# Scale vector first with the bias added late, the second shift vector on GpSimd, and an up projection fed before its norm

## The chip, the cores and the metric

The kernel runs on the 8 cores of one Trainium2 chip. The time is that of the slowest core, from launch to the last store, in microseconds (us). The engines are TensorE (PE; its weight loads are PEld), VectorE (DVE), ScalarE (ACT), GpSimd (POOL) and SyncE (SP, which here only issues DMAs).

## The reference

One layer on x of 2048 tokens x 1024 channels, with one conditioning vector c. Six modulation vectors of 1024 numbers come from c and a 1024 x 6144 matrix:

```
mod = silu(c) @ w_ada + b_ada ; sh1, sc1, gt1, sh2, sc2, gt2 = split(mod, 6)
h = rms_norm(x, g_mix) * (1 + sc1) + sh1
q_lat, kv_lat, k_rope, glu_in, gate_a, gate_b = split(h @ w_in)        # 384, 256, 32, 1024, 1024, 1024
q = rms_norm(q_lat, g_q) @ w_uq ; k_nope, v = rms_norm(kv_lat, g_kv) @ w_ukv ; rope on q and k_rope
y_attn = causal attention(q, k, v) @ w_o_attn                           # 8 heads
y_conv = silu(layer_norm(depthwise conv of 31 taps(glu))) @ w_pw2
x = x + gt1 * ((sigmoid(gate_a) * y_attn + sigmoid(gate_b) * y_conv) @ w_out)
h = rms_norm(x, g_ffn) * (1 + sc2) + sh2
g, up = split(h @ w_gu) ; x = x + gt2 * ((silu(g) * up) @ w_down) ; out = rms_norm(x, g_final)
```

All in fp32.

## The kernel before

Tokens are cut into 16 blocks of 128. Each core owns two of them (slots of the order 0 and 8) and computes their output; the key and value latents of all 16 blocks are computed by every core. An fp32 matrix is split into a rounded high part and a low part (value minus high part), and a product is three matmul passes (high x high, high x low, low x high).

The program has three stages, `latents`, `attend` and `mix`, with a barrier between. In each stage the five engines run lists written out by hand, in order; semaphores tie them. So whatever stands behind a waiting instruction on its engine, or on its DMA queue, waits too.

**latents.** SP loads 8 tiles of w_ada for the shift sh1, w_lat (the latent columns of w_in), 8 tiles for the scale sc1, then x block by block into 3 buffers; behind x5 it loads w_uq and w_ukv. DVE multiplies each w_ada tile by its element of silu(c) and accumulates in `macc` (L546); PE sums the partitions (L414, `mod_sums`). a1 = (1 + sc1) * g_mix scales w_lat: ACT makes the high part, DVE the low part (L614). The shift enters as a bias row sh1 @ w_lat: ACT's products `bprod`, PE's sums L484. Block b then is: ACT rounds x (L324) and squares it (L329), POOL forms the low part (L254), DVE sums the squares over channel tiles (L597), PE runs 24 matmuls of 288 columns (L438; own blocks 24 of 384 too, L442), PE sums squares (L425), DVE reads out with norm and bias (L563). One and two blocks later the latents get their own statistics (ACT L338, L341), norm (DVE L575), rope (POOL) and are turned by PE transposes (L455, L457, for queries L460) into the bank `B_TURN + unit % 2`, from which ACT (L349) and DVE (L583, L586) take the high and low parts; a unit is the keys or the own queries of one block. The turn of a unit waits for the low part of two units ago. Last come the own queries (L474).

**attend.** PE expands values and keys (L924, L918), turns the queries (L990), then goes through 24 scores of 1024 keys (L951), each with an exponential on ACT (L820), transposes and the product with values. Rope rows of the keys come from DRAM in three loads of 34 rows x 16 KB (SP, L746). POOL forms gt1 and sc2 (L767, L769, L771) while scores run, from 256 KB tiles that SP loads (L753).

**mix.** PE streams jobs of 24 matmuls of 256 columns (L1389): glu, gates, convolution output, output projection ("out", 8 jobs, `mix_y`), up projection ("up", 44 jobs, `mix_h_h`), down (`mix_hid`). Each job's 512 KB of weights are loaded by SP (L1241), rounded by ACT (L1283) and split by POOL (L1267). sh2 and gt2 are formed here by DVE from 512 KB tiles (L1480, loads L1248). Ahead of up: x1's root mean square, then multiply, shift and split of the 8 rows of h2 (L1598).

## Time and profile before

| | |
|---|---|
| median of 3 runs | 682.57 us (677.17 to 684.12) |
| profiled execution | 675.8 us, span of its slowest core 674.0 us |
| spans of the cores | 663.0 to 674.0 us |
| TensorE busy | 585.8 us, 87% of the span |
| VectorE, ScalarE, GpSimd busy | 370.7, 358.8, 404.3 us |
| latents, attend, mix | to about 144 us, 147 to 325 us, from 326 us |
| moved by DMA | 99.67 MB, 148 GB/s in the mean |

A row of the timeline has start and duration in us, engine, line and operation, and in brackets how long the engine was idle before it and what ended that. Lines are those of the program before.

### The profile page before, as it was taken

To read this page: it belongs to the slowest core of one execution; us is meant where nothing else is said; L and a number is where in the kernel's file an instruction comes from. 1 tells how busy PE (TensorE), PEld (TensorE's weight loads), DVE (VectorE), ACT (ScalarE), POOL (GpSimd) and SP (SyncE) were. 2 spreads that over 40 slices of the span, in tenths; PEclk is the share of its full clock that TensorE was granted. 3 is DMA by queue.
4 is the path that set the end of the run, shared out by engine and by line. 5 is a ranking of instruction groups with operands and counts; after the bars stand their busy time and mean duration, and the time that the engine had idled before them with its cause. 6 is when DMAs were issued, how large, how long until landed. Compare 5 with 4: busy or idle time off the path is not lost.

```text
span 674.0 us, 10830 instructions; the slowest of 8 cores (663.0 to 674.0 us)
## 1 busy us (share of the span) xinstructions
PE 585.8 (87%) x4074; PEld 546.1 (81%) x4074; DVE 370.7 (55%) x680; ACT 358.8 (53%) x630; POOL 404.3 (60%) x282
## 2 busy tenths in 40 slices
PE   0348989989888899887899999986999999999993
PEld 0338988878677677776799999975999999999993
DVE  2658896955778878865299984836122222110003
ACT  3348776744665656778444436536444444434431
POOL 0004784510078778225497885857689999877871
PEclk9986989989998999997699999987999999999998
DMA  7982843001233332300466752398376756565611
GB/s 206 276 281 72 257 134 101 2 20 53 76 89 100 96 108 81 139 1 1 160 214 212 261 186 94 100 292 295 104 244 216 252 186 192 177 179 165 175 53 62
DMA packets 34404, 99.67 MB, mean 148 GB/s; under 512 B 3904, under 2 KB 4928, under 8 KB 33856
## 3 DMA queue, kind: packets, MB, share of 16 engines
q1 hardware_dynamic: 32432, 95.22, 45.6%
q10 hardware_dynamic: 1920, 3.76, 1.7%
q8 instruction: 32, 0.52, 0.3%
q14 instruction: 20, 0.16, 0.1%
HBM read 97.33 MB, written 1.64 MB: 147 GB/s over the span
## 4 chain that ended last, share of the span: by engine, by line
PE 35%; DVE 11%; DMA 2%; ACT 1%; issue 1%; DVEq 0%; SPq 0%; ACTq 0%
PE ps L1389 34%; DVE ps L1520 7%; PE ps L1375 1%; DMA kept_rest_raw<-in_w_out 1%; DMA kept_rest_raw<-in_w_glu 1%; DVE kept_attn_attn L1525 1%; DVE mix_final_final L1640 0%; DVE mix_macc_macc L1480 0%; DVE kept_a L1527 0%; DVE mix_gate L1603 0%; ACT kept_rest_wt L1283 0%; DVE ps L1516 0%; DVE mix_nrm L1635 0%; DVE mix_nrm L1592 0%; DVE mix_h_h L1598 0%
## 5 line engine op out<-in xcount | busy, mean ns | idle before, releaser
L1267 POOL TENSOR_TENSOR kept_ring_wt<-kept_rest_raw,kept_ring_wt 128x1024 fp32r<-128x1024 f32 (+1 forms) x47 | 111.3, 2369 | 37.1 <-ACT kept_ring_wt L1283 37.1
L1389 PE MATMUL ps<-mix_h_h,kept_ring_wt 128*128 128x256 f32 x792 | 97.6, 283 | 6.5 <-DVE mix_h_h L1598 6.5
L1389 PEld LDWEIGHTS ps<-mix_h_h,kept_ring_wt 128*128 128x128 f32 x792 | 96.2, 191 | 7.1 <-issue 6.2
L1283 ACT ACTIVATE kept_ring_wt<-kept_rest_raw 128x1024 fp32r<-128x1024 f32 (+1 forms) x47 | 49.0, 1042 | 78.0 <-PE ps L1389 64.3
L1267 POOL TENSOR_TENSOR kept_ring_wt<-kept_ring_raw,kept_ring_wt 128x1024 fp32r<-128x1024 f32 (+1 forms) x32 | 77.3, 2418 | 17.3 <-ACT kept_ring_wt L1283 17.2
L254 POOL TENSOR_TENSOR latents_xs<-latents_xraw,latents_xs 128x1024 fp32r<-128x1024 f32 x16 | 38.5, 2407 | 76.6 <-ACT latents_xs L324 76.5
L1620 DVE TENSOR_TENSOR ps<-ps,mix_over_act_out 128x256 f32<-128x256 f32 x22 | 9.5, 432 | 98.9 <-PE ps L1389 94.1
L438 PE MATMUL ps<-latents_wlat,latents_xs 128*128 128x288 f32 x384 | 61.1, 312 | 1.8 <-DVE latents_wlat L614 1.8
L1389 PE MATMUL ps<-kept_own_h,kept_ring_wt 128*128 128x256 f32 (+1 forms) x432 | 58.6, 297 | 1.8 <-PEq L735 1.8
L1389 PEld LDWEIGHTS ps<-kept_own_h,kept_ring_wt 128*128 128x128 f32 x432 | 57.9, 193 | 2.2 <-issue 2.2
L438 PEld LDWEIGHTS ps<-latents_wlat,latents_xs 128*128 128x128 f32 x384 | 57.0, 201 | 2.0 <-issue 1.8
L1283 ACT ACTIVATE kept_ring_wt<-kept_ring_raw 128x1024 fp32r<-128x1024 f32 (+1 forms) x32 | 33.4, 1047 | 44.0 <-PE ps L1389 39.8
L1267 POOL TENSOR_TENSOR kept_rest_wt<-kept_rest_raw,kept_rest_wt 128x1024 fp32r<-128x1024 f32 (+1 forms) x17 | 43.2, 2540 | 11.0 <-ACT kept_rest_wt L1283 11.0
L1389 PE MATMUL ps<-mix_hid_hid,kept_ring_wt 128*128 128x256 f32 x396 | 49.3, 282 | 0.0
L1389 PEld LDWEIGHTS ps<-mix_hid_hid,kept_ring_wt 128*128 128x128 f32 x396 | 47.7, 188 | 0.3
L1520 DVE SCALAR_TENSOR_TENSOR ps<-mix_u,kept_wdw,ps 128x256 f32<-128x256 f32 x116 | 45.8, 475 | 0.0
L951 PE MATMUL ps<-attend_key_key,kept_qry 98*128 98x512 f32 x144 | 41.9, 421 | 2.5 <-ACT attend_prob_prob L820 2.5
L820 ACT ACTIVATE attend_prob_prob<-ps,attend_small_ntop 128x1024 f32<-128x1024 f32 x24 | 26.8, 1116 | 23.8 <-DVE attend_small_ntop L1049 23.8
L975 PEld LDWEIGHTS ps<-attend_pt_pt,kept_val_val 128*128 128x128 f32 x192 | 28.2, 206 | 13.0 <-DVE attend_pt_pt L1016 11.2
L975 PE MATMUL ps<-attend_pt_pt,kept_val_val 128*128 128x256 f32 x192 | 30.9, 307 | 8.0 <-DVE attend_pt_pt L1016 8.0
L769 POOL TENSOR_TENSOR attend_ada_wada<-attend_ada_wada,kept_c_act 128x512 f32<-128x512 f32 x28 | 29.3, 1047 | 13.5 <-DMA attend_ada_wada<-in_w_ada 13.5
L771 POOL TENSOR_TENSOR attend_ada_macc<-attend_ada_macc,attend_ada_wada 128x512 f32<-128x512 f32 x28 | 35.9, 1281 | 2.2
(223 smaller groups left out, 1245.8 us busy)
## 6 DMA issues: line engine op xcount, KB each, us to landing
kept_rest_raw<-in_w_gu SPq DMA_DIRECT2D x26, 512.0 KB, 4.7
kept_ring_raw<-in_w_gu SPq DMA_DIRECT2D x18, 512.0 KB, 4.8
latents_keys_wada<-in_w_ada SPq DMA_DIRECT2D x16, 512.0 KB, 8.0
latents_xraw<-in_x SPq DMA_DIRECT2D x16, 512.0 KB, 4.1
attend_ada_wada<-in_w_ada SPq DMA_DIRECT2D x32, 256.0 KB, 2.8
mix_wada_wada<-in_w_ada SPq DMA_DIRECT2D x16, 512.0 KB, 7.1
kept_rest_raw<-in_w_gate SPq DMA_DIRECT2D x10, 512.0 KB, 4.6
kept_rest_raw<-in_w_down SPq DMA_DIRECT2D x9, 512.0 KB, 4.6
```

What stands on the lines that cost most here:

```text
L254: pool.tensor_tensor(xs[:, b % XBUFS, 1], xraw[:, b % XBUFS], xs[:, b % XBUFS, 0].bitcast(F32), ALU.subtract)\
L438: ins = pe.matmul(ps[:, B_KV + b % 2, 0:LATW], xs[:, b % XBUFS, m, f, :], wlat[:, s, f, QL:], start=(f == 0 and s == m == 0), stop=(f == D ...
L769: pool.tensor_tensor(src, src, scale, ALU.mult).then_inc(ada_step, 1)
L771: pool.tensor_tensor(macc[:, q % 2, :], macc[:, q % 2, :], src, ALU.add).then_inc(ada_step, 1)
L820: act.activation(prob[:, g % 3, :], ps[:, b:b + 2, :].rearrange("p a t -> p (a t)"), ACT.Exp, bias=ntop[:, n:n + 1], scale=SCALE, accum_ou ...
L951: ins = pe.matmul(out, k.qry[0:KROWS, h, m, s, :], key[0:KROWS, h % KBUFS, n, c * BANK:(c + 1) * BANK], start=(m == n == 0), stop=(m == 1 ...
L975: ins = pe.matmul(ps[:, B_OUT, 0:2 * P], val[:, h // 2, place + 4 * c + j, h % 2, :], pt[:, c, j].rearrange("p a t -> p (a t)"), start=(be ...
L1267: pool.tensor_tensor(wt[j % WT][:, 1, 0:tiles], raw[j % RAW][:, 0:tiles], wt[j % WT][:, 0, 0:tiles].bitcast(F32), ALU.subtract).then_inc(w ...
L1283: act.activation(wt[j % WT][:, 0, 0:tiles], raw[j % RAW][:, 0:tiles], ACT.Copy).then_inc(w_hi, 1)
L1389: ins = pe.matmul(out_, wt[j % WT][:, s, f], moving(n, m), start=(first and n == 0 and s == m == 0), stop=(last and n == len(tiles) - 1 an ...
L1520: ins = dve.scalar_tensor_tensor(dst, src, scale, acc, ALU.mult, ALU.add)
L1620: dve.tensor_tensor(staged(t), ps[:, bank_of("up", 2 * t + 1), 0:TOK], act_out[:, t % 2, 0:TOK], ALU.mult).then_inc(dve_taken, 1)
```

## The change

In `latents` the scale is formed first, and w_lat is scaled at once. The shift's products go between the blocks (`MODS`), its sums behind block 7, and the bias sums behind block 8 (`EARLY`). Blocks 0 to 7 are read out without the bias, kept, and shifted later (`shift`). Their statistics, norm, rope and turns follow in batches by the table `POST`. In `attend` POOL forms sh2 first, while values are expanded; the rope-key loads move from SP's queue to ACT's; the queries are turned in the middle of the values. In `mix` the sh2 products go; h2 is x1 * a2 without the norm, with sh2 as two more columns; the up results are multiplied by the norm and get the bias from that column.

```diff
-    PARTS = (SH1, SC1)
+    PARTS = (SC1, SH1)
+    acc2 = ps[:, B_TURN:B_TURN + 2, :].rearrange("p a t -> p (a t)")
-    UP_BLOCK = 9
+    UP_BLOCK = 12
+    POST = (9, 9, 9, 10, 10, 10, 11, 11, 11, 12, 12, 12, 13, 14, 15, 16)
+    posts = [[b for b in range(BLOCKS) if POST[b] == i] for i in range(BLOCKS + 3)]
+    MODS = (1, 1, 1, 1, 1, 1, 2)
...
                 for n in range(DT):
                     load_ada(n)
+                load_x(0)
                 for i in range(DT // 2):
...
-                    if b == 5:
+                    if b == 10:
                         sp.wait_ge(mod_step, 2 * DT)
                         sp.wait_ge(bias_done, DT)
...
-                    if 1 <= b <= BLOCKS:
-                        for unit in units_of[b - 1]:
+                    for i in posts[b]:
+                        for unit in units_of[i]:
                             lat_stats(unit)
-                    if b >= 3:
-                        for unit in units_of[b - 3]:
+                    for i in posts[b - 2] if b >= 2 else ():
+                        for unit in units_of[i]:
                             turn_high(unit)
...
+                    if b == EARLY - 1:
+                        mod_sums(1)
                     if b + 1 < BLOCKS:
                         sum_squares(b + 1)
+                    if b == EARLY:
+                        bias_sums()
                     if b == BLOCKS:
                         own_queries()
-                    if b >= 2:
-                        for unit in units_of[b - 2]:
+                    for i in posts[b - 1] if b else ():
+                        for unit in units_of[i]:
                             turn(unit)
...
+                def shift(unit):
+                    kind, i = UNITS[unit]
+                    at, bank, width = (row(i), B_BIAS + 1, LATW) if kind == "kv" else (qlat[:, i, :], B_BIAS, QL)
+                    dve.wait_ge(taken, unit + 1)
+                    dve.tensor_tensor(at, ps[:, bank, 0:width], at, ALU.add).then_inc(biased, 1)
...
-    PARTS, HALF, ADA_RING = (GT1, SC2), D // 2, 2
-    M_STEPS = {6: 0, 12: 1, 18: 2, 19: 3}
+    PARTS, HALF, ADA_RING, FIRST_RING = (SH2, GT1, SC2), D // 2, 2, 4
+    M_STEPS = {0: 0, 1: 1, 7: 2, 12: 3, 18: 4, 19: 5}
...
-                sp.wait_ge(qr_step, 8)
-                for i in range(KBUFS):
-                    sp.dma_start(key[NOPE:KROWS, i].bitcast(F32), k.kr_dram).then_inc(rope_loaded[i], 16)
...
-    PARTS = (SH2, GT2)
+    PARTS = (GT2,)
...
+                        act.activation(h2[:, i, 0, 0:TOK], x1[:, i, :], ACT.Identity, scale=k.a2[:, i:i + 1])\
+                            .then_inc(h2_hi, 1)
...
+                        ins = product(j, ps[:, b, 0:SHIFT.stop], range(DT), lambda f, m: h2[:, f, m, 0:SHIFT.stop],
+                                      wait=None if i else h2_lo)
...
+                    dve.tensor_tensor(odd[:, 0:TOK], odd[:, 0:TOK], nrm[:, :], ALU.mult).then_inc(up_scaled, 1)
...
+                    dve.scalar_tensor_tensor(staged(t), odd[:, 0:TOK], ubias[:, 2 * t + 1:2 * t + 2],
+                                             act_out[:, t % 2, 0:TOK], ALU.add, ALU.mult).then_inc(dve_taken, 1)
```

PE in `latents` before, around block 9: `latents_wlat` and `latents_xs` are the operands of a block, the rows from `kept_ident` the turn of one unit.

```order
L438 MATMUL ps<-latents_wlat,latents_xs 128x288 [waits latents_lat_done,latents_x_lo]
L438 MATMUL ps<-latents_wlat,latents_xs 128x288 x23
L425 MATMUL ps<-kept_ones,latents_xsq 128x1 [waits latents_std_done,latents_x_red]
L455 MATMUL ps<-kept_ident,latents_lat 128x128 [waits latents_rope_step,latents_turn_lo,latents_lat_normed]
L455 MATMUL ps<-kept_ident,latents_lat 128x128
L457 MATMUL ps<-kept_ident,latents_ropet 32x128
```

The same engine after, around block 11:

```order
L461 MATMUL ps<-latents_wlat,latents_xs 128x288 [waits latents_taken,latents_x_lo]
L461 MATMUL ps<-latents_wlat,latents_xs 128x288 x23
L448 MATMUL ps<-kept_ones,latents_xsq 128x1 [waits latents_std_done,latents_x_red]
L478 MATMUL ps<-kept_ident,latents_early_lat 128x128 [waits latents_rope_step,latents_turn_lo,latents_lat_normed]
L478 MATMUL ps<-kept_ident,latents_early_lat 128x128
L480 MATMUL ps<-kept_ident,latents_ropet 32x128
L478 MATMUL ps<-kept_ident,latents_early_lat 128x128 [waits latents_rope_step,latents_turn_lo,latents_lat_normed]
L478 MATMUL ps<-kept_ident,latents_early_lat 128x128
L480 MATMUL ps<-kept_ident,latents_ropet 32x128
L478 MATMUL ps<-kept_ident,latents_early_lat 128x128 [waits latents_rope_step,latents_turn_lo,latents_lat_normed]
L478 MATMUL ps<-kept_ident,latents_early_lat 128x128
L480 MATMUL ps<-kept_ident,latents_ropet 32x128
```

One unit between two blocks has become three (four where an own block is among them), none of them with a change in its waits.

SP's queue in `latents` before, from the last w_ada tiles on:

```order
L208 DMA latents_keys_wada<-in_w_ada 128x2x512 [waits latents_mod_step] x8
L216 DMA latents_xraw<-in_x 128x1024 [waits latents_rows_stored]
L216 DMA latents_xraw<-in_x 128x1024 x2
L216 DMA latents_xraw<-in_x 128x1024 [waits latents_x_lo,latents_x_sq] x3
L235 DMA latents_later_uq_raw<-in_w_uq 128x2304 [waits latents_wl_lo,latents_wl_hi,latents_bias_done,latents_mod_step]
L236 DMA latents_later_ukv_raw<-in_w_ukv 128x2048
L216 DMA latents_xraw<-in_x 128x1024 [waits latents_x_lo,latents_x_sq] x10
```

And after, its last rows:

```order
L234 DMA latents_xraw<-in_x 128x1024 [waits latents_x_lo,latents_x_sq]
L226 DMA latents_keys_wada<-in_w_ada 128x2x512 [waits latents_mod_step] x3
L234 DMA latents_xraw<-in_x 128x1024 [waits latents_x_lo,latents_x_sq] x3
L258 DMA latents_later_uq_raw<-in_w_uq 128x2304 [waits latents_wl_lo,latents_wl_hi,latents_bias_done,latents_mod_step]
L259 DMA latents_later_ukv_raw<-in_w_ukv 128x2048
L234 DMA latents_xraw<-in_x 128x1024 [waits latents_x_lo,latents_x_sq] x5
```

The two weight loads stood behind x5 and now stand behind x10; they wait for the same semaphores, and five blocks of x are behind them.

PE in `attend` after, around the third score (`attend_first_macc` holds the products of sh2); before, the score rows (L951) followed each other here without the rows from `attend_first_macc`:

```order
L1029 MATMUL ps<-attend_key_key,kept_qry 128x512 [waits attend_aux_lo]
L1029 MATMUL ps<-attend_key_key,kept_qry 128x512 x2
L1007 MATMUL ps<-kept_ones,attend_first_macc 128x1 [waits attend_ada_step,attend_aux_lo]
L1007 MATMUL ps<-kept_ones,attend_first_macc 128x1 x3
L1029 MATMUL ps<-attend_key_key,kept_qry 128x512 [waits attend_aux_lo,attend_exp_done]
L1029 MATMUL ps<-attend_key_key,kept_qry 128x512 x2
```

The sums of the second half of sh2 stand ahead of the third score.

## Rows read from the trace of the kernel before

**Rows 1.** The page: busy times, and GpSimd's adds (busy, mean ns | idle before).

```profile
PE 585.8 (87%) x4074; PEld 546.1 (81%) x4074; DVE 370.7 (55%) x680; ACT 358.8 (53%) x630; POOL 404.3 (60%) x282
...
L771 POOL TENSOR_TENSOR attend_ada_macc<-attend_ada_macc,attend_ada_wada 128x512 f32<-128x512 f32 x28 | 35.9, 1281 | 2.2
```

**Rows 2.** Waits of PE: line, what it waited for, total us, times, longest.

```profile
PE ps L414 <- DVE latents_macc_macc L546: 34.4, 2, 25.8
```

**Rows 3.** Timeline, 0 to 60 us: start, us, engine, line [idle before <- releaser].

```profile
24.42 1.28 DVE L546 SCALAR_TENSOR_TENSOR latents_macc_macc<-latents_keys_wada,kept_c_act,latents_macc_macc 128x1024 f32<-128x1024 f32 x1 [3.80 <-DMA latents_keys_wada<-in_w_ada]
...
38.05 0.94 PEld L484 LDWEIGHTS ps<-latents_early_bprod,kept_ones 128*128 128x128 f32 x4 [0.33 <-ACT latents_early_bprod L312]
...
39.18 0.94 PEld L484 LDWEIGHTS ps<-latents_early_bprod,kept_ones 128*128 128x128 f32 x4 [0.19 <-ACT latents_early_bprod L312]
...
49.11 3.57 PE L414 MATMUL ps<-kept_ones,latents_macc_macc 128*128 128x1 f32 x16 [8.53 <-DVE latents_macc_macc L546]
...
57.12 1.06 PE L438 MATMUL ps<-latents_wlat,latents_xs 128*128 128x288 f32 x3 [1.77 <-DVE latents_wlat L614]
```

**Rows 4.** Timeline, 75 to 144 us, and one row of the windows (clock behind the engines).

```profile
76.01 0.40 ACT L338 ACTIVATE latents_free_junk<-latents_lat 128x256 f32<-128x256 f32 x1
...
76.73 0.36 ACT L349 ACTIVATE kept_latn<-ps 128x256 fp32r<-128x256 f32 x1
...
78.72 0.50 DVE L563 SCALAR_TENSOR_TENSOR latents_lat<-ps,latents_rstd,latents_free_bias 128x288 f32<-128x288 f32 x1
...
79.22 1.97 DVE L597 TENSOR_REDUCE latents_xsq<-latents_sq 128x128 f32<-128x1024 f32 x1
...
88.47 4.88 PE L438 MATMUL ps<-latents_wlat,latents_xs 128*128 128x288 f32 x24
...
105.19 3.44 PE L438 MATMUL ps<-latents_wlat,latents_xs 128*128 128x288 f32 x24
...
113.53 0.38 PE L425 MATMUL ps<-kept_ones,latents_xsq 128*128 128x1 f32 x2 [1.21 <-DVE latents_xsq L597]
...
136.79 6.51 PE L474 MATMUL ps<-latents_later_uq,latents_keys_qlt 128*128 128x384 f32 x36
...
143.68 0.27 PE L457 MATMUL ps<-kept_ident,latents_ropet 128*32 128x128 f32 x1
...
88.00:91.00 3.00, 3.00 (x15) 2.94 (x16) 3.00 (x6) 2.69 (x6) 2.42 (x6) 0.55 0.56 168
```

**Rows 5.** DMA issues of the first 150 us (count, KB each, median us to landing); ACT at launch.

```profile
latents_xraw<-in_x SPq DMA_DIRECT2D x16, 512.0 KB, 4.1
...
latents_later_uq_raw<-in_w_uq SPq DMA_DIRECT2D x1, 1152.0 KB, 7.8
...
13.37 3.62 ACT L301 ACTIVATE latents_rows_key_hi<-latents_rows_key_raw 2x4096 fp32r<-2x4096 f32 x1 [8.43 <-DMA latents_rows_qry_raw<-in_qry_rows]
```

**Rows 6.** Timeline, 146 to 188 us, and one row of the windows.

```profile
146.66 23.47 PE L924 MATMUL ps<-kept_uv,kept_latn 128*128 128x512 f32 x96 [2.71 <-PEq L196]
...
170.16 43.77 SPq L753 DMA_DIRECT2D attend_ada_wada<-in_w_ada  x13
...
183.11 1.03 PE L951 MATMUL ps<-attend_key_key,kept_qry 98*128 98x512 f32 x3 [2.52 <-ACT attend_prob_prob L820]
...
185.02 1.04 POOL L767 TENSOR_TENSOR attend_ada_macc<-attend_ada_wada,kept_c_act 128x512 f32<-128x512 f32 x1 [44.63 <-DMA attend_ada_wada<-in_w_ada]
...
187.31 1.12 ACT L820 ACTIVATE attend_prob_prob<-ps,attend_small_ntop 128x1024 f32<-128x1024 f32 x1 [3.62 <-DVE attend_small_ntop L1049]
...
155.00:160.00 5.00, 5.00 (x24) 4.13 (x23) 2.37 (x4) 2.39 (x4) 0.00 (x0) 1.00 0.12 52
```

**Rows 7.** Timeline of PE in the last stage.

```profile
429.75 5.98 PE L1389 MATMUL ps<-mix_y,kept_ring_wt 128*128 128x256 f32 x48
...
468.43 0.98 PE L1389 MATMUL ps<-mix_h_h,kept_ring_wt 128*128 128x256 f32 x3 [5.79 <-DVE mix_h_h L1598]
...
596.01 4.17 PE L1389 MATMUL ps<-mix_hid_hid,kept_ring_wt 128*128 128x256 f32 x34
```

More of the change, by code:

```diff
@@ L57 @@
 LATW = KVL + ROPE
+EARLY, SLOTTED = 8, 11
+ROWW = SLOTS * 2 * SEQ // P
 WLAT = QL + LATW
@@ L113, in latents @@
     xs = sb("xs", [P, XBUFS, 2, DT, P], F32R)
-    rows = Places(nc, "latents_rows", wlat_at, sb.at)
-    mask_rows = [(rows(f"{n}_raw", [SLOTS, 2 * SEQ]), rows(f"{n}_hi", [SLOTS, 2 * SEQ], F32R)) for n in ("key", "qry")]
+    late = [Places(nc, f"latents_late{i}", k.h_at + (2 * i + 1) * SEQ * 2, k.h_at + (2 * i + 2) * SEQ * 2) for i in range(3)]
+    ang, turns = late[0]("ang", [P, BLOCKS * ROPE]), late[0]("turns", [P, BLOCKS * ROPE])
+    sh1b = late[1]("sh1b", [P, DT, P])
+    mask_rows = [(late[2](f"{n}_raw", [P, ROWW]), late[2](f"{n}_hi", [P, ROWW], F32R)) for n in ("key", "qry")]
     sq = sb("sq", [P, 2, DT, P])
@@ L172, in latents, with row @@
     squared = [units_of[b][-1] + 1 for b in range(BLOCKS)]
+    def row(b):
+        return early[:, b] if b < SLOTTED else lat[:, b % 3]
     with ExitStack() as ctx:
@@ L279, in _ @@
                 x_low(1)
-                for b in range(BLOCKS + 1):
-                    if b + 2 < BLOCKS:
-                        x_low(b + 2)
-                    if b:
-                        rope(b - 1)
+                for i in range(BLOCKS + 1):
+                    if i + 2 < BLOCKS:
+                        x_low(i + 2)
+                    for b in posts[i]:
+                        rope(b)
             @block.scalar
@@ L454, in turn @@
                         for f in range(KT):
-                            pe.transpose(ps[:, bank, f * P:(f + 1) * P], lat[:, i % 3, f * P:(f + 1) * P],
+                            pe.transpose(ps[:, bank, f * P:(f + 1) * P], row(i)[:, f * P:(f + 1) * P],
                                          k.ident[:, :])
@@ L624, in _ @@
                         reduce_squares(b + 1)
-                    if 1 <= b <= BLOCKS:
-                        for unit in units_of[b - 1]:
+                    for _ in range(MODS[b] if b < len(MODS) else 0):
+                        product(mods)
+                        mods += 1
+                    for i in posts[b]:
+                        for unit in units_of[i]:
+                            if i < EARLY:
+                                shift(unit)
+                    for i in posts[b]:
+                        for unit in units_of[i]:
                             normalize(unit)
-                    if b >= 3:
-                        for unit in units_of[b - 3]:
+                    for i in posts[b - 2] if b >= 2 else ():
+                        for unit in units_of[i]:
                             turn_low(unit)
@@ L928, in expand @@
                         for i in range(HALF // P):
-                            ins = pe.matmul(bank[:, i:i + 1], macc[:, p % 2, i * P:(i + 1) * P], k.ones[:, 0:1], start=True,
+                            ins = pe.matmul(bank[:, i:i + 1], ada_sum(p)[:, i * P:(i + 1) * P], k.ones[:, 0:1], start=True,
                                             stop=True)
@@ L982, in products @@
                     ins.then_inc(pv_done, 1)
-                for what in first[:BLOCKS]:
+                for what in first[:MIDDLE]:
                     expand(what)
@@ L991, in _ @@
                     ins.then_inc(qt_done, 1)
-                for what in first[BLOCKS:]:
+                for what in first[MIDDLE:]:
                     expand(what)
@@ L1222, in two @@
             return ap.rearrange("p (s t) -> p s t", s=SLOTS)
+        shift2 = k.mod[:, SH2 * DT:(SH2 + 1) * DT].unsqueeze(2).broadcast_to([P, DT, 2])
         with nc.Block() as block:
```

340 lines of the change are left out of this document (192 added, 148 removed).

## The prediction, made before the changed kernel was run

> **What bounds the kernel now.** I read the busy shares first: TensorE (PE) works 585.8 of 674.0 us, so a change pays only where PE waits, or where it issues less [rows 1]. The list of what PE waits for names the places: 34.4 us for the products of the modulation vectors on VectorE (DVE), line L414, 25.8 of it at launch [rows 2]; and 5.8 us ahead of the up projection [rows 7]. The diff touches both. Nothing in the list stands at the start of `attend` that the change could remove; there it can only add. So I worked the three stages one by one, each as a timeline of PE and of the engine it would wait for.
>
> **Latents, the head.** Before: the shift's last product starts at 24.42; the scale's sums run at 49.11 for 3.57, and PE's first latent matmul is at 57.12, when DVE has the first low part of the weights [rows 3]. After: the scale is first, so its last product ends at 25.7, sums take 3.6 and a1 is ready near 30. x0 is loaded ahead of w_lat, which puts w_lat's last load near 35.5; the low half follows at 37.9 and block 0, whose last matmuls wait for it, ends near 39. The 8 products of the shift now stand in DVE's iterations 0 to 6. DVE per block: the read-out and reciprocal 0.50 (78.72 to 79.22), the row sum 1.97, a product 1.28, issue 0.2: 3.95 together against PE's 3.44 [rows 3, 4]. From block 1 at 43.8 that gives block 7 at 68.1, mod sums 1.8, and block 8, which also forms queries and takes 7.4, from 73.9 to 81.3. The bias sums now are 16 wide fp32 matmuls behind block 8. A pair of such (four weight loads of two passes each) came every 1.13 us before, from 38.05 to 39.18 [rows 3]; 8 pairs are 9.1: 90.7. Before, block 8 was over near 104.8, since the sum of squares of block 11, two blocks of 3.44 and a wait of 1.21 later, is at 113.53 [rows 4]. **14 us ahead** here, with 7 to 18 as bounds (pairs at half clock, products hidden).
>
> **Latents, x11.** The loads of w_uq and w_ukv wait for the bias sums, which used to end before block 0 and now end at 90.7; they stand on SP's queue ahead of x11 to x15. 1152 + 1024 + 512 KB at 230 GB/s or so (the first took 7.8 us to landing, behind nothing but itself and x5, an x 4.1 [rows 5]; 11.8 for all) puts x11 in at about 102.5. On ScalarE (ACT) the rounding of x11 comes in iteration 9 ahead of the statistics of blocks 0 to 2, which hold up everything. ACT: 1.9 for the two passes over x11, 4 units at 0.72 (76.01 to 76.73 [rows 4]) gives 107.4; DVE's 4 units and the row sum give the sum of squares of block 11 at about 111. Before it was at 113.53 [rows 4]. So 2.5 of the 14 are left. Bounds: 105 (landing at once) to 115.
>
> **Latents, the turns.** This is the largest term. PE's transposes use two banks: the turn of a unit waits until ACT and DVE have emptied the one of two units ago. Before, one unit stands per block, and they are one or two blocks behind; PE's row of block 9 follows its predecessor without a wait, 3.44 us long [rows 4]. Now 3 or 4 units follow each other on PE in iterations 10 to 13, with the next block's matmuls queued behind. ACT's and DVE's part of the same units is written one iteration later, and there behind ACT's rounding and squares of x (1.9) and up to 4 units of statistics (2.9). So the third turn waits for the next iteration of ACT, PE stands, and the work that overlapped runs in series. A cycle is then, for iteration 11: standard deviation 0.2, x 1.9, statistics 2.9, rounding and rest of a unit 0.42 + 0.54, remaining turns 0.8, block 3.44, sum of squares 0.3 = 10.5. In the same way 9.7 (3 units), 8.7, 7.6 (no x any more, w_uq rounding instead) and 3.9 for block 15, then 7.2 for the own queries (6.51 [rows 4]) and turns: 47.6 from the sum of squares of 11 to the end. Before it was 143.95 - 113.53 = 30.4. **17.2 more.** With 2.5 ahead this ends 14.7 behind. To that: 1 for the w_uq/w_ukv rounding, moved from iteration 9 to 12, that now trails the last block; and the clock. A block after a 2.02 us wait took 4.88 instead of 3.44, with a granted clock of 0.55 in 88 to 91 [rows 4]. Four cycles with gaps of 4 to 6 us: 4 x 1.5 = 6. Latents: **+22**, bounds +15 (no clock loss, cheap sums) to +30.
>
> **Attend.** The products of SH2 (16 on GpSimd, POOL) have to be over before scores 2. POOL was idle 44.63 us there, until 185.02 [rows 6]; a multiply takes 1.04 there and an add 1.28 [rows 1, 6], 2.38 a pair with issue. With data at hand from 3.5 us after the stage's start (146.66, 2.7 behind the last transpose [rows 4, 6]): 2 x 1.04 + 14 x 2.38 = 35.4, done at +38.9. Scores 2 ran at 183.11, +36.45; the second exponential came 4.2 later at 187.31, +40.65 [rows 6]. So: +38.9 + 0.2 + 4.2 = +43.3, **2.7 us later** as the floor. But the loads aren't alone: the rope keys (3 x 544 KB, 34 rows of 16 KB) now start on ACT's queue at the same time as SP's loads of w_ada. Before, these loads moved only 52 GB/s at a DMA share of 0.12 in 155 to 160: two of 16 engines [rows 6]. Every 256 KB load has rows on these two as well. If an engine takes turns at each row, a load's 8 rows wait for 8 rows of 16 KB, some 4.7 us a load instead of 2.4, until the 51 key rows of an engine are gone at about +35 (before, the first load of w_ada behind the keys, issued at 170.16, was in at 185.02, +38 [rows 6]); then 7 to 8 remaining products at 2.38 end near +52.3, and the second exponential is 16 us late. If it takes turns in larger pieces, 21. What speaks for taking turns: at launch ACT waited 8.43 us, until 13.37, for 2 rows of 16 KB on its queue beside SP's 512 KB loads [rows 5]. Against: there the long rows were the ones that suffered; the short rows of w_ada might be served first. I take **+16**, bounds +2.7 and +21. The Trainium skill (DMA: Bandwidth & Descriptors, Queues, rings and completion order) says that an engine goes round-robin between the queues it has work for and drains a packet of several descriptors before it switches; by that rule the larger pieces hold, and the stage would be 21 late, the sum 710. Its section "Why a DMA increments its semaphore by 16 and not by 1" has a transfer run on the largest count up to 16 that divides its rows, 2 for 34 rows; the share of 0.12 agrees. The transposes of the queries in mid values, and ACT's key loads ahead of its read-outs, cost nothing beyond an issue of 0.3 each.
>
> **Mix.** Eight products at 1.28 (DVE), their 512 KB loads, mod sums of 1.84 and the chain norm, multiply, shift, split ahead of up 0 go. Before: the output projection starts at 429.75; up begins at 468.43 after a wait of 5.79, and its last matmul is followed by down at 596.01 [rows 7]. After: 8 jobs of 24 matmuls and a row sum at 3.05 = 24.4, to 454.1; the last h2 column is split within 1.5 us, under up 0, which needs it 2.5 in. Then 44 up jobs at 0.1178 x 24 = 2.83, 124.2, plus 2 columns in 256, 0.9: 579.3 against 596.01. DVE's new work per pair of up jobs (two copies, two multiplies 0.43 each, one 0.5, the split) is about 2.5 of 5.66 and hides; if it didn't, PE's banks would wait. **-16**, bounds -12 (a late weight at the start of up) to -17. Nothing after it changes but the last modulation sums.
>
> **The sum.** +22 + 16 - 16 = +22. Against the profiled execution (675.8, span 674.0) 698, against the median of 682.57: **704.5 us**. That execution lies 6.8 under the median, inside the runs' 677 to 684. A measurement of this kernel tells 1% from no change, 675.7 to 689.4.
>
> **The rivals.** B: SP's short loads aren't held up by the key rows; attend costs 2.7: +22 + 2.7 - 16 = +9, 691.5 (684 to 698). For it: the keys fill two engines only. F: x11 doesn't stall (it lands early, or ACT has slack): latents +13, sum +13, some 695. For it: the 2.7 MB might move at the 300 GB/s at which other stretches ran. C, faster: PE isn't held at the turns. The place is iterations 10 to 13; the price 17.2 + 6 + the x11 term. It decides whether ACT has the first unit's bank emptied before PE asks for the third, which needs ACT to be a block ahead. Then latents end 5 early, attend +3, mix -16: 664.6 (655 to 675). Against it: the order of both programs is fixed, and ACT's iteration b waits for the sum of squares of b, which PE issues just ahead of the turns. D: the up stage doesn't keep its stream (DVE or weights late by a few us), or loads of keys hold longer: 717. That the change doesn't do what it says: the order shows it does.
>
> **How the numbers follow.** The forecast 0.45, B 0.17, F 0.12, C 0.15, D 0.11. The predicted time is the forecast's. The range of 682 to 718 leaves out C and the far half of D. Faster by over 1%: C, 0.15. Within 1%: the low ends of B and F, 0.1. Slower: 0.75.
>
> **What the changed profile would show.** Head: the first latent matmul near 33 instead of 57, block 8 over near 81. x11: ACT waiting for x11's DMA some 10 us in iteration 9. Turns: PE waits of 4 to 7 us at L478, four of them, clock 0.5 to 0.6 behind each, and the stage ending near 166. Attend: POOL waiting for `attend_first_wada` at each load up to 35 us in, PE's L1007 then waiting some 14 us. Mix: no wait at L1389 <- mix_h_h over 1 us, up in 125 us. Wrong if L478 has no waits over 1 us, or if the loads keep a 2.4 us pace beside the keys.

## The result: 5.7% slower, 723.8 us against 683.35

| | before | after |
|---|---|---|
| median | 683.35 us (677.17 to 685.26, 4 runs) | 723.8 us (718.4 to 734.98, 4 runs) |
| ratio | | 1.0568, 95% interval 1.0329 to 1.0807 |
| span of the profiled execution | 674.0 us (core 0) | 716.6 us (core 3) |

The granted clock below is the share of its full speed that TensorE was given; in some executions the cores of one die have a lower one and take some per cent longer (two of the four of the changed kernel), the ratio leaves these out and so isn't 723.8 by 683.35, and on the second chip below, where cores 0 to 3 did so every time, stages are means over cores 4 to 7.

The forecast was 704.5, slower, with a range to 718. The direction was right and the size was not: 40 us instead of 22. To see where, I took from PE's timeline of each core where a stage begins and ends. Means over the 8 cores, in us:

| | before | after | difference | forecast |
|---|---|---|---|---|
| last transpose of latents | 143.3 | 165.5 | +22.2 | +22 |
| start of attend (first value matmul) | 145.9 | 170.1 | +24.2 | (in it) |
| length of attend, to the first glu matmul | 177.7 | 209.2 | +31.5 | +16 |
| glu to the output projection | 102.8 | 102.4 | -0.4 | 0 |
| output projection, with the wait ahead of up | 36.5 | 25.5 | -11.0 | -16 with the next row |
| up projection | 127.9 | 125.1 | -2.8 | |
| down, to PE's last matmul | 69.0 | 69.1 | 0 | 0 |

From the start of attend on they add up to +41.4. Two of the three terms fit; **attend took twice its term**.

### The profile after

PE's waits name the new ones (core 3, the slowest; line, what it waited for, total us, times, longest). The head's wait is one instead of two; the turns (L478), the sum of squares (L448) and the second sum of sh2 (L1007) are new against [rows 2].

```profile
PE ps L440 <- DVE latents_macc_macc L574: 25.0, 1, 25.0
...
PE ps L1007 <- DVE kept_mod L1106: 21.1, 2, 20.4
...
PE ps L448 <- DVE latents_xsq L641: 14.1, 4, 10.5
...
PE ps L478 <- DVE latents_lat L619: 10.9, 3, 4.8
...
PE ps L478 <- DVE latents_free_qlat L619: 8.3, 1, 8.3
```

PE in `latents`. First latent matmul at 31.04 (57.12 in [rows 3]), bias sums behind block 8, then the gaps: 10.54 for block 11's sum of squares, 8.33, 4.85, 3.40 and 2.67 at the third turns. Blocks behind a gap take 4.5 to 5.0 instead of 3.44.

```profile
31.04 1.06 PE L461 MATMUL ps<-latents_wlat,latents_xs 128*128 128x288 f32 x3 [2.46 <-DVE latents_wlat L656]
...
78.29 9.29 PE L509 MATMUL ps<-latents_keys_wraw,latents_late_sh1b 128*128 128x384 f32 x32
...
105.78 0.58 PE L448 MATMUL ps<-kept_ones,latents_xsq 128*128 128x1 f32 x2 [10.54 <-DVE latents_xsq L641]
...
116.08 0.66 PE L478 MATMUL ps<-kept_ident,latents_early_lat 128*128 128x128 f32 x2 [8.33 <-DVE latents_free_qlat L619]
...
117.24 4.84 PE L461 MATMUL ps<-latents_wlat,latents_xs 128*128 128x288 f32 x24
...
127.76 0.66 PE L478 MATMUL ps<-kept_ident,latents_early_lat 128*128 128x128 f32 x2 [4.85 <-DVE latents_lat L619]
...
136.99 0.41 PE L478 MATMUL ps<-kept_ident,latents_early_lat 128*128 128x128 f32 x2 [3.40 <-DVE latents_lat L619]
...
146.27 0.41 PE L478 MATMUL ps<-kept_ident,latents_lat 128*128 128x128 f32 x2 [2.67 <-DVE latents_lat L619]
...
155.29 6.50 PE L497 MATMUL ps<-latents_later_uq,latents_keys_qlt 128*128 128x384 f32 x36
...
167.07 14.08 PE L1002 MATMUL ps<-kept_uv,kept_latn 128*128 128x512 f32 x48 [4.63 <-PEq L214]
```

ACT there: 9.39 us for x11, then x and the statistics of three batches, and only at 114.72 the first part of the turned bank for which PE has waited since 107.75.

```profile
97.81 1.06 ACT L341 ACTIVATE latents_xs<-latents_xraw 128x1024 fp32r<-128x1024 f32 x1 [9.39 <-DMA latents_xraw<-in_x]
...
99.72 0.40 ACT L355 ACTIVATE latents_free_junk<-latents_early_lat 128x256 f32<-128x256 f32 x1
...
108.46 1.04 ACT L341 ACTIVATE latents_xs<-latents_xraw 128x1024 fp32r<-128x1024 f32 x1
...
114.72 0.36 ACT L366 ACTIVATE kept_latn<-ps 128x256 fp32r<-128x256 f32 x1
```

GpSimd in `attend` (the stage starts at 167.07). From the fifth load on it waits for each of w_ada's up to the tenth; products come 5.9 to 6.5 us apart up to 208.55, and from 212.39 on every 2.33. The second half of sh2 ends at 228.79, +61.7.

```profile
183.56 1.04 POOL L839 TENSOR_TENSOR attend_first_wada<-attend_first_wada,kept_c_act 128x512 f32<-128x512 f32 x1 [3.66 <-DMA attend_first_wada<-in_w_ada]
...
189.67 1.04 POOL L839 TENSOR_TENSOR attend_first_wada<-attend_first_wada,kept_c_act 128x512 f32<-128x512 f32 x1 [3.71 <-DMA attend_first_wada<-in_w_ada]
...
196.10 1.04 POOL L839 TENSOR_TENSOR attend_first_wada<-attend_first_wada,kept_c_act 128x512 f32<-128x512 f32 x1 [4.02 <-DMA attend_first_wada<-in_w_ada]
...
202.03 1.04 POOL L839 TENSOR_TENSOR attend_first_wada<-attend_first_wada,kept_c_act 128x512 f32<-128x512 f32 x1 [3.54 <-DMA attend_first_wada<-in_w_ada]
...
208.55 1.04 POOL L837 TENSOR_TENSOR attend_first_macc<-attend_first_wada,kept_c_act 128x512 f32<-128x512 f32 x1 [4.13 <-DMA attend_first_wada<-in_w_ada]
...
212.39 1.04 POOL L839 TENSOR_TENSOR attend_first_wada<-attend_first_wada,kept_c_act 128x512 f32<-128x512 f32 x1 [2.81 <-DMA attend_first_wada<-in_w_ada]
...
227.53 1.26 POOL L841 TENSOR_TENSOR attend_first_macc<-attend_first_macc,attend_first_wada 128x512 f32<-128x512 f32 x1
```

Who waited for that: ACT ahead of its first exponential, PE ahead of its second sum; the second exponential is at 235.43, +68.4, against +40.65 in [rows 6]. ACT waits because the buffers of sh2's tiles lie where the exponentials are written: the first two exponentials wait for the 14th and the 16th product. The row of PE's sum names DVE, but the add that it needs, L841 on GpSimd, ended at 228.79, just ahead of it.

```profile
224.19 1.28 ACT L894 ACT_TABLE_LOAD   x1 [20.79 <-POOL attend_first_macc L841]
...
235.43 1.11 ACT L894 ACTIVATE attend_prob_prob<-ps,attend_small_ntop 128x1024 f32<-128x1024 f32 x1 [4.39 <-DVE attend_small_ntop L1127]
```

```profile
228.93 1.84 PE L1007 MATMUL ps<-kept_ones,attend_first_macc 128*128 128x1 f32 x8 [20.45 <-DVE kept_mod L1106]
```

And the windows (length, PE busy, then granted clock, DMA share, GB/s): PE stands in 215 to 225, at 0.50, and on this core the clock is 0.71 in 230 to 290.

```profile
215.00:225.00 10.00, 0.00 (x0) 0.50 0.47 132
...
230.00:260.00 30.00, 28.45 (x123) 0.71 0.32 98
...
260.00:290.00 30.00, 27.69 (x133) 0.71 0.32 97
```

On core 0 the same stretch of the stage had 0.89 and 1.00.

```profile
234.00:264.00 30.00, 26.88 (x136) 0.89 0.34 98
...
264.00:294.00 30.00, 26.07 (x156) 1.00 0.34 97
```

The last stage, against [rows 7]: output projection from 487.96, up at 513.49 without a wait, down at 638.54. That is 25.5 + 125.1, where core 0 of before took 38.7 + 127.6.

```profile
487.96 5.97 PE L1466 MATMUL ps<-mix_y,kept_ring_wt 128*128 128x256 f32 x48
...
513.49 3.23 PE L1466 MATMUL ps<-mix_h_h,kept_ring_wt 128*128 128x258 f32 x24
```

```profile
638.54 5.81 PE L1466 MATMUL ps<-mix_hid_hid,kept_ring_wt 128*128 128x256 f32 x48
```

### The profile page after: what moved, and what is told of

Its sections match the earlier page's. It is cut to its first block and busy times, and to the rows that moved or that the text cites. A ratio compares the mean times of both kernels' runs of the same rounds, so it can differ in the third digit from the quotient of the medians.

```text
span 716.6 us, 10971 instructions; the slowest of 8 cores (703.3 to 716.6 us)
## 1 busy us (share of the span) xinstructions
PE 604.4 (84%) x4074; PEld 563.5 (79%) x4074; DVE 402.5 (56%) x767; ACT 352.5 (49%) x625; POOL 432.9 (60%) x308
## 5 line engine op out<-in xcount | busy, mean ns | idle before, releaser
L1347 POOL TENSOR_TENSOR kept_ring_wt<-kept_rest_raw,kept_ring_wt 128x1024 fp32r<-128x1024 f32 (+1 forms) x47 | 113.2, 2413 | 29.2 <-ACT kept_ring_wt L1363 29.2
L1466 PE MATMUL ps<-mix_h_h,kept_ring_wt 128*128 128x258 f32 x792 | 95.7, 280 | 0.0
L461 PE MATMUL ps<-latents_wlat,latents_xs 128*128 128x288 f32 x384 | 63.6, 320 | 2.5 <-DVE latents_wlat L656 2.5
L461 PEld LDWEIGHTS ps<-latents_wlat,latents_xs 128*128 128x128 f32 x384 | 59.5, 210 | 2.8 <-issue 2.5
L1029 PE MATMUL ps<-attend_key_key,kept_qry 98*128 98x512 f32 x144 | 49.3, 480 | 0.0
L1347 POOL TENSOR_TENSOR kept_rest_wt<-kept_rest_raw,kept_rest_wt 128x1024 fp32r<-128x1024 f32 (+1 forms) x17 | 41.0, 2414 | 8.8 <-ACT kept_rest_wt L1363 8.8
L1115 DVE TENSOR_REDUCE attend_small_top<-ps 128x1 f32<-128x1024 f32 x24 | 29.3, 1220 | 28.3 <-PE ps L1029 28.3
L1053 PEld LDWEIGHTS ps<-attend_pt_pt,kept_val_val 128*128 128x128 f32 x192 | 31.5, 232 | 12.8 <-DVE attend_pt_pt L1094 10.9
L1053 PE MATMUL ps<-attend_pt_pt,kept_val_val 128*128 128x256 f32 x192 | 33.3, 326 | 8.4 <-DVE attend_pt_pt L1094 8.4
L841 POOL TENSOR_TENSOR attend_ada_macc<-attend_ada_macc,attend_ada_wada 128x512 f32<-128x512 f32 x28 | 35.9, 1282 | 2.2
L868 ACT ACTIVATE attend_pt_pt<-ps 128x512 fp32r<-128x512 f32 x48 | 26.7, 596 | 19.2 <-PE ps L1040 18.5
```

The source lines that it names most:

```text
L461: ins = pe.matmul(ps[:, B_KV + b % 2, 0:LATW], xs[:, b % XBUFS, m, f, :], wlat[:, s, f, QL:], start=(f == 0 and s == m == 0), stop=(f == D ...
L841: pool.tensor_tensor(ada_sum(q), ada_sum(q), src, ALU.add).then_inc(ada_step, 1)
L868: act.activation(pt[:, c, :, 0, :], bank.rearrange("p (j t) -> p j t", t=P), ACT.Copy)\
L1029: ins = pe.matmul(out, k.qry[0:KROWS, h, m, s, :], key[0:KROWS, h % KBUFS, n, c * BANK:(c + 1) * BANK], start=(m == n == 0), stop=(m == 1 ...
L1053: ins = pe.matmul(ps[:, B_OUT, 0:2 * P], val[:, h // 2, place + 4 * c + j, h % 2, :], pt[:, c, j].rearrange("p a t -> p (a t)"), start=(be ...
L1115: dve.reduce_max(top[:, g:g + 1], ps[:, b:b + 2, :].rearrange("p a t -> p (a t)"), AX_X)\
```

## The experiments

They ran in four lots: experiments 1 to 4 and, later, 10 on one chip, 5 to 7 on a second, 8 and 9 on a third. The kernel before took 695.0, 696.6, 700.8 and 677.8 us there. So times are set against the kernel before of the same lot. Stages are set against runs of the same chip where one has the stage unchanged. The kernel before has stages from the chip of the result above and from the second one alone; where they stand in for another chip the text says so. The changed kernel as a whole ran only on the chip of the result and on the second one, so experiments 1 to 4 are read by their stages.

### 1. Key loads as 32 and 2 rows

```diff
-                    act.dma_start(key[NOPE:KROWS, i].bitcast(F32), k.kr_dram).then_inc(rope_loaded[i], 16)
+                    act.dma_start(key[NOPE:NOPE + ROPE, i].bitcast(F32), k.kr_dram[0:ROPE]).then_inc(rope_loaded[i], 16)
+                    act.dma_start(key[NOPE + ROPE:KROWS, i].bitcast(F32), k.kr_dram[ROPE:]).then_inc(rope_loaded[i], 16)
```

> The changed kernel, with each of the three rope-key loads issued as 32 rows and 2 rows instead of 34, so that the 32 rows can be spread over more DMA engines. Theory (the sh2 products are late because every w_ada load has rows on the two DMA engines that the 34-row key loads fill): the loads land every 2.4 us or faster, GpSimd's last product ends about 39 us after the stage starts instead of 61.7, the second exponential comes at about +43 instead of +68, the 20 us wait of PE's second sh2 sum (L1007) is under 2 us, and the lower clock behind it (0.7 to 0.8 on half of the cores for 100 us) goes too: 723.8 becomes 685 to 698. Rival (GpSimd's loads are slow since SP issues them too late, or any DMA load beside the value expansion is slow): loads stay at 6 us apart, time within 1% of 723.8. Second rival (the low clock on some cores is not caused by that wait): the wait goes but those cores stay at 0.7 to 0.8; about 697 to 702.

Measured: 728.45 against 694.97, ratio 1.0467 (1.0407 to 1.0526). The second sh2 sum starts at +47.4 in the mean (61.4 in the changed kernel), attend is 191.4 long; on the same chip experiments 3 and 4, with attend unchanged, have 205.7 and 205.9. GpSimd, whose stage began at 173.5: one wait of 8.19 us, then products at 2.37.

```profile
194.04 1.04 POOL L839 TENSOR_TENSOR attend_first_wada<-attend_first_wada,kept_c_act 128x512 f32<-128x512 f32 x1 [8.19 <-DMA attend_first_wada<-in_w_ada]
...
219.68 1.26 POOL L841 TENSOR_TENSOR attend_first_macc<-attend_first_macc,attend_first_wada 128x512 f32<-128x512 f32 x1
```

The theory holds in the mechanism: same bytes, other spread over the engines, and the 6 us pace is gone. In the packet records up to 16 key rows are under way at a time here, and never more than two in the changed kernel. The sizes I gave were too good: the keys still come in one burst, for which GpSimd waits 8 us, so the products end at +47 instead of +39, PE still waits 10 us there, and the time isn't 685 to 698. The low clock behind the wait didn't show here on any core (attend 188 to 194 on all), but on this chip it didn't in experiments 3 and 4 either, with the wait of 20 us still there, so this run doesn't tell whether the wait brings it. The ratio is 1.047, against 1.057 on the chip of the result and 1.066 (747.15 by 700.75) on that of experiment 5; this chip ran the up projection in 133 to 140 us.

### 2. One key load of three beside the products

```diff
-                for i in range(KBUFS):
+                for i in range(1):
                     act.dma_start(key[NOPE:KROWS, i].bitcast(F32), k.kr_dram).then_inc(rope_loaded[i], 16)
...
+                sp.wait_ge(qr_step, 8)
+                for i in range(1, KBUFS):
+                    sp.dma_start(key[NOPE:KROWS, i].bitcast(F32), k.kr_dram).then_inc(rope_loaded[i], 16)
```

> The changed kernel with only the first of the three rope-key loads beside the w_ada loads; the two others are issued on SP's queue behind the sixteenth w_ada load of sh2. Theory of shared engines: contention lasts for 17 key rows per engine instead of 51, so some 2 to 3 of the w_ada loads take 6 us, the rest 2.4, and the last sh2 product ends at about +46; the second exponential at about +52; 700 to 712. If the delay has nothing to do with the number of key rows in flight, the product ends at +60 as before.

Measured: 730.47 us (2 runs) against 694.97; second sum at +44.7, attend 191.1. Behind the first products two loads are late now (2.69 and 2.15 us of waiting), where six were.

```profile
190.82 1.04 POOL L842 TENSOR_TENSOR attend_first_wada<-attend_first_wada,kept_c_act 128x512 f32<-128x512 f32 x1 [2.69 <-DMA attend_first_wada<-in_w_ada]
...
195.38 1.04 POOL L842 TENSOR_TENSOR attend_first_wada<-attend_first_wada,kept_c_act 128x512 f32<-128x512 f32 x1 [2.15 <-DMA attend_first_wada<-in_w_ada]
```

A third of the key rows, about a third of the late loads: 17 rows an engine make 2 loads late, 51 make 6 late. Each load's 8 rows on one of the two engines cost the passage of about 8 key rows. The time of 700 to 712 that I expected missed: I had set it against 683, and the kernel before takes 695 on this chip.

### 3. w_uq and w_ukv behind x12

```diff
-                    if b == 10:
+                    if b == 12:
```

> The changed kernel with the loads of w_uq and w_ukv behind x11 and x12 instead of behind x10. Theory: ScalarE's wait of 9.4 us for x11 in iteration 9 goes, and PE's 10.5 us wait for the sum of squares of block 11 shrinks to 3 to 4 (four units of statistics and norm stay ahead); the stage latents ends 6 to 8 us earlier than at 162.4. Rival: the wait is set by the statistics and shifts of blocks 0 to 2 anyway, and the stage ends within 2 us of 162.4.

Measured: 732.47 us, ratio 1.0525 (1.0473 to 1.0578); latents end at 158.1 in the mean. Experiments 1 and 2, with latents unchanged on this chip, have 166.5 and 168.5, so it is 8 to 10 earlier. The sum of squares of block 11 starts at 102.0 in the mean (110.1 and 112.1 there), and from it to the end of the stage it takes 56.1, where there it is 56.4. It waits 2.75 instead of 10.54, and the turn behind it still 8.33.

```profile
103.09 0.59 PE L448 MATMUL ps<-kept_ones,latents_xsq 128*128 128x1 f32 x2 [2.75 <-DVE latents_xsq L641]
...
113.39 0.66 PE L478 MATMUL ps<-kept_ident,latents_early_lat 128*128 128x128 f32 x2 [8.33 <-DVE latents_free_qlat L619]
```

### 4. Banks emptied in the iteration of the turn

```diff
-                    for i in posts[b - 2] if b >= 2 else ():
+                    for i in posts[b - 1] if b else ():
```

(on ACT and on DVE)

> The changed kernel with ScalarE's and VectorE's emptying of a turned bank written in the same iteration as PE's turn (one earlier). Theory: PE's waits at L478 (8.3, 4.9, 3.4 and 2.7 us) were for a part of another engine's list that stood behind x rounding and statistics; they shrink to 1 to 2 each, and the stage ends 8 to 12 us earlier than at 162.4. Rival: in the same iteration ScalarE stands and waits for PE's block instead, x rounding gets late, and the waits move to L461 or the sum of squares: ends within 3 us of 162.4, or later.

Measured: 736.59 us (3 runs) against 694.97; latents end at 157.6, 9 to 11 before experiments 1 and 2. Here the sum of squares of block 11 starts where it did there (109.6, against 110.1 and 112.1), and from it to the end it takes 48.0 instead of 56.4. The waits at L478 shrink from 19.2 in all to 5.5 (the largest 2.5), but those for the sum of squares grow from 14.1 to 21.9: part of the rival holds too.

```profile
PE ps L448 <- DVE latents_xsq L641: 21.9, 7, 12.3
...
PE ps L478 <- DVE latents_free_qlat L619: 2.5, 1, 2.5
...
PE ps L478 <- DVE latents_early_lat L619: 1.9, 1, 1.9
...
PE ps L478 <- DVE latents_lat L619: 1.1, 1, 1.1
```

### 5. Before and after on one chip

> The kernel before, profiled beside the next kernels, since the stages of the first experiments ran at a lower clock in the last stage (up projection 133 to 140 us) than the two executions shown so far (125 and 128). Theory: that clock belongs to the chip it ran on and not to the kernels: this run shows an up projection above 130 us too, if it falls on such a chip, and a time near 695. Rival: only the changed kernels show it, and this run's up projection takes 128.

> The changed kernel, profiled on the same chip as its neighbours. Mean over the cores: latents end near 165, attend near 209, output projection 25.5. If the low clock of half of the cores in attend (0.7 to 0.8 behind the 20 us wait) belongs to the change, it shows again, on some cores; if not, the cores differ from the first execution.

Measured: 702.03 and 747.15 us (3 runs each), 45 us apart. On cores 4 to 7 latents end at 140.2 and 165.8, attend takes 174.9 and 204.9, output projection 35.5 and 26.1, up 132.4 and 129.5. So the slow up projection belongs to the chip. Attend is 203 to 207 long on all eight cores: the spread of the first execution, 204 to 219, with clocks of 0.70 to 0.81 on cores 2, 3, 6 and 7 in 235 to 325, did not come again.

### 6. Old latents, new attend and mix

The function of the stage `latents` and the shape of its two mask inputs are those of before; no line is changed beyond.

> The changed kernel with the stage latents of the kernel before: only the parts in attend and mix are changed. Theory: the stages add, so the mean end of latents is 143 instead of 165 and everything behind keeps its length: 20 to 24 us less than the changed kernel, 15 to 20 us more than the kernel before. Rival: the contention in attend comes from the changed latents (late loads, late key store), so attend shortens too.

Measured: 720.02 us against 747.15 of the changed kernel (27 less) and 700.75 of before (19 more). That is a little more than the 20 to 24 less that I expected. Latents end at 142.3, attend takes 207.5, output projection 26.3, up 128.3. So the stages add, and attend is as long as with the new latents (204.9): the contention has nothing to do with them. PE's second sum still waits for some 20 us:

```profile
207.69 1.84 PE L957 MATMUL ps<-kept_ones,attend_first_macc 128*128 128x1 f32 x8 [20.59 <-DVE kept_mod L1056]
```

### 7. The same with the key loads as 32 and 2 rows

The diff of experiment 1 on that kernel.

> As the neighbour, with the key loads as 32 and 2 rows. Theory: latents as before (143), attend 14 to 16 us shorter than in the changed kernel but still 12 to 15 longer than before (last sh2 product at about +47, second exponential at about +53), mix 14 shorter than before: within 1% of the kernel before, 0 to 3 us above it. Rival: with the products hidden the attend stage is as long as before plus 3, and this beats the kernel before by 10 us (1.5%).

Measured: 707.97 us, 7 above before (1.0%), where I had said 0 to 3. Attend takes 192.6, 14.9 less than in experiment 6 and still 17.7 longer than before, where I had said 12 to 15; the second sum is at +49.6.

```profile
193.98 1.83 PE L958 MATMUL ps<-kept_ones,attend_first_macc 128*128 128x1 f32 x8 [13.14 <-DVE kept_mod L1057]
```

### 8. sh2 last in attend instead of first

```diff
-    PARTS, HALF, ADA_RING = (GT1, SC2), D // 2, 2
-    M_STEPS = {6: 0, 12: 1, 18: 2, 19: 3}
+    PARTS, HALF, ADA_RING = (GT1, SC2, SH2), D // 2, 2
+    M_STEPS = {6: 0, 9: 1, 12: 2, 16: 3, 20: 4, 23: 5}
```

(latents and the rest of attend as before, mix as after)

> Stage latents and the start of attend as before; in attend GpSimd forms gt1, sc2 and then sh2, 48 products instead of 32 in the same two buffers; the mix stage is that of the changed kernel. Theory: GpSimd is idle behind its 32nd product, so the 16 more cost attend 0 to 3 us, and the mix stage is 13 to 16 shorter: 10 to 15 us (1.5 to 2.2%) below the kernel before on the same chip. Rival: GpSimd's late products hold up its first splits of the mix weights or the scaled x of the own blocks, the stage attend ends 8 or more later, and the time is that of before within 1%.

Measured: ratio 1.0011 (0.9975 to 1.0046): the rival. Against the kernel before on the chip of the result, mix is 14 shorter (output 25.2, up 125.3) and attend 15.8 longer (193.5). GpSimd's last product ends at 317.2, and only then come the splits of the first mix weights and the scaling of the own x, 174.8 after the stage's start where before it was 153. PE waits for what follows from that, 9.1 us at once in the first row below, and 5.2 for a sum of the products:

```profile
PE ps L977 <- DVE attend_pt_pt L1018: 11.9, 5, 9.1
...
PE ps L931 <- POOL attend_ada_macc L773: 6.7, 2, 5.2
```

```profile
317.18 4.64 POOL L776 TENSOR_TENSOR kept_ring_wt<-kept_ring_raw,kept_ring_wt 128x1024 fp32r<-128x1024 f32 x2
...
321.77 1.66 POOL L784 TENSOR_TENSOR attend_over_hx<-kept_own_xh,attend_over_hstd 128x316 f32<-128x316 f32 x2
```

### 9. The same with mended late-bias latents

Experiments 3 and 4 together in front of experiment 8's attend.

> As the neighbour, but with the changed stage latents, mended at both places: w_uq and w_ukv behind x12, banks emptied in the iteration of the turn. Theory: the two waits are independent, so the mean end of latents comes 14 to 16 us before 165, at 150; that is still 6 to 8 behind the 143 of the old order, and the whole 5 to 9 us slower than the neighbour. Rival: one wait hid the other (the x11 wait fills with turn work), only the larger gain of 8 remains, end at 157. If it ends below 143 the late bias pays.

Measured: ratio to before 1.0111 (1.0049 to 1.0172), so 1.0% above the neighbour. Latents end at 147.7, attend starts at 153.0, 8.2 after the neighbour's 144.8. That is 17.8 before the 165.5 of the changed kernel on the chip of the result, where I had expected 14 to 16: the two waits add, and the late bias still loses with both taken out.

### 10. sh2 on VectorE, earlier, and the up projection fed before its norm

```diff
-    PARTS = (GT2,)
+    PARTS = (SH2, GT2)
-    step_job = [at_job["up", 4 * i] for i in range(DT)]
+    step_job = [at_job["gate", DT + i] for i in range(4)]
+    step_job += [at_job["conv", 1], at_job["conv", 2], at_job["conv", 3], at_job["out", 0]]
+    step_job += [at_job["up", 4 * i] for i in range(DT)]
...
+                modulate(1)
                 for c in range(CT):
                     dve.wait_ge(ln_summed, 1)
...
+                modulate(3)
...
+                    if m < 4:
+                        modulate(1)
```

(latents and attend of before; sums of sh2 behind job 5 of the output projection)

> Stages latents and attend of the kernel before; in mix the up projection is fed without its norm as in the changed kernel, and VectorE forms sh2 as before but earlier: four products in its gap around the layer norm, four in the first four jobs of the output projection, sums behind job 5. Theory: the stages keep their lengths (attend 178), the output projection takes 25.5 plus the 1.8 of the sums and up to 2 of waits instead of 36.6, up 125 to 127: 8 to 12 us (1.2 to 1.8%) below the kernel before. Rival: the four products in the gap delay the norm of the convolution and PE waits there as long as it gained: within 1% of before. Second rival: the 512 KB loads of w_ada keep the output projection waiting for its weights whoever uses them: gain 3 to 6.

Measured: 691.33 us against 696.64, ratio 0.9931 (0.9901 to 0.9961). That is 0.7% faster than the kernel before, a small gain but one that the interval bears out. The output projection takes 31.8 in the mean instead of 36.5 (of before on the chip of the result); the wait ahead of up is 1.52, with the sums of 1.84 in between.

```profile
454.84 1.84 PE L1402 MATMUL ps<-kept_ones,mix_macc_macc 128*128 128x1 f32 x16
...
464.83 3.12 PE L1391 MATMUL ps<-mix_h_h,kept_ring_wt 128*128 128x258 f32 x24 [1.52 <-DVE mix_h_h L1609]
```

The gain is 5 us, less than the 8 to 12 I expected. The second rival gave 3 to 6, but its mechanism isn't there: in the output projection PE waits 0.7 to 1.8 for ACT and 1.5 to 1.7 ahead of up, and never for weights. The first rival isn't either: from glu to the output projection it takes 110.7, and 109.0 to 110.1 in experiments 1 to 4 on this chip. There the output projection takes 26.7 to 27.3, so forming sh2 here costs 4.5 to 5 us of it. Up took 135 in the mean, and no profile of before exists on this chip, so what the clock took of the gain stays open.

## Why the prediction missed, step by step

**Head of latents: right.** Block 8 ended at 78.2 (forecast 81.3), the bias sums at 87.6 (90.7).

**x11: right.** ACT waited 9.39 us for it; the sum of squares of block 11 came at 109.1 in the mean (105.8 on core 3) instead of 111. Experiment 3 takes the wait out and gives 8 to 10 us back.

**Turns: right.** From that sum to the end of the stage it took 56.3 us in the mean, instead of 47.6 plus 6 for the clock and 1 for the tail; waits of 8.3, 4.9, 3.4 and 2.7 at L478 and blocks of 4.5 to 5.0 behind them. Experiment 4 moves the emptying alone and takes 14 of 19 us off these waits, of which 8.4 arrive at the end. That +22.2 meets +22 so closely is luck: the part up to the sum was 2 too high and the part behind it 2 too low, and the bounds ran from +15 to +30. The term of 1 for the tail was small: attend started 4.6 behind the last transpose instead of 2.7, since ACT's rounding of w_ukv (moved to iterations 12 to 18) trailed it.

**Attend: the failed step.** I wrote "some 4.7 us a load instead of 2.4, until the 51 key rows of an engine are gone at about +35; then 7 to 8 remaining products at 2.38 end near +52.3, and the second exponential is 16 us late", with 21 as the upper bound. Measured on core 3: 5.9 to 6.5 us a load, key rows under way until +44.3, 7 products behind them, the last one over at +61.7, the second exponential 27.7 late. The mechanism is the forecast one: experiments 1 and 2 change only how the key rows are spread or how many there are, and the pace follows. What failed is the term "a load's 8 rows wait for 8 rows of 16 KB, some 4.7 us" and the end at +35 that goes with it.

The packet records of the traces (start and duration of each row that a queue moved) show what it should have been. Before, a key row takes 0.64 us in the mean and the next one of its engine follows at once: the 51 of an engine last from +4.5 to +37.1. I had priced them at 0.59 and the short rows at nothing. After, one 2 KB row of w_ada, 0.08 us, stands between two key rows of an engine in 74 of 100 places on core 3, a key row takes 0.67, and the 51 last from +6.6 to +44.3, 0.74 each. Between two landings of w_ada loads 8 or 9 key rows pass on an engine there, so a load takes 8.5 x 0.74 = 6.3 us.

So the last key row came 9 us later than forecast: 1.6 since they started at +6.6 and not near +5, 2.6 for 0.64 instead of 0.59, 5 for the short rows between and what the key rows lost by them. The products behind carried this on. Another 2.2 I had left out: exponential 1 came 6.6 behind the last product instead of 4.4. PE had stood for 20 us, was at a granted clock of 0.50, and the sum took 1.84 (0.95 for the first half of sh2 in experiment 1). It took 1.84 behind each such wait in experiments 1 to 4, and these were of 7 to 22 us. The upper bound of 21 has no sum behind it in the prediction, and was no bound.

Behind it the low clock on four cores lengthened attend from about 206 to 219 on the slowest one, some 13 of the 42.6 us of that profiled execution. In the mean the four cores without it took 206.0, 28 more than before, and the four with it 212.5. The other execution of this kernel with a profile, on a second chip, lacks it, and is 45 us slower than before all the same, so it is no fixed part of the price; why those cores and not the others stayed low is open.

The Trainium skill (DMA: Bandwidth & Descriptors, Queues, rings and completion order) has an engine drain a packet of several descriptors from one queue before it switches to the next. The trace doesn't agree: in 74 of the 100 places on the two shared engines it is one row of 16 KB, one of 2 KB and one of 16 KB again. The measurement decides here, so turns at each row, on which the forecast was built, was the right one of its two cases.

**Mix: right.** -14 in the mean (forecast -16, bounds -12 to -17); on the slowest cores 166.3 to 150.6, -15.7. Experiments 6 to 8 repeat it in three combinations, -13 to -14. Its cover was right too: PE never waited for the split h2 rows.

**The rivals.** C (no wait at the turns) and F (x11 no stall) are refuted by the rows, B (no contention) by the 6 us pace of GpSimd's products. C's 664.6 also took attend at +3, which is B's case; with the forecast's +16 it would have been 677.6, within 1% of before. D named what came true, key loads that hold longer, at 0.11, but its 717 was still 7 too low. The mistake in the chances was to stop the range at 718 when the largest unknown, the contention, had an upper end without a sum.

## What to carry to other kernels

When a transfer with few long rows shares DMA engines with many short ones, price a turn as one long row plus one short one (here 0.67 + 0.08 us) and not by the long transfer's own rate, and look first whether another split of its rows ends the sharing: 32 and 2 rows instead of 34 gave back 14 to 15 us of attend on each of two chips. Work moved to an idle engine is free only if what is queued behind it there isn't due: sh2 cost 30 to 33 us at the start of attend, 16 at its end, and on VectorE in a gap near the consumer it left a gain of 0.7%. Batches that go through two buffers lost 8 us here because they were emptied one iteration after their filling, and a late bias that turns a pipeline into batches has to win back the gaps and the clock behind them.

## What the runs showed that I had not expected

- The same stage differs between chips more than most changes: the up projection of the changed kind took 125 to 127 us on two chips, at a granted clock of about 1.00, and 128 to 141 on the two others, at 0.81 to 0.97. The kernel before had 127 to 128 on the chip of the result and 132 to 142 on the second. As a whole it took 677.8 to 702.0.
- PE at a full stop of 20 us was granted 0.50 and, on four cores of one execution, 0.70 to 0.81 for the 90 us behind. The longest attend was there 15 us over the shortest; in the four other profiled executions with the same stop 4 to 6, and in the two of the kernel before, without it, 5.5 and 10.
